# Smaller hand-over pieces, another order of the first loads and of the last block in a hybrid decoder layer with a mixture of experts

**Profiler page.** How to read it: one execution, slowest core, us unless ns; L and a number is a source line. 1 busy time by engine, 2 the same in 40 slices (tenths; PEclk the granted TensorE clock), 3 DMA queues, 4 the chain that set the end, 5 groups by cost and what they waited for, 6 DMA issues and landing times.

```text
span 1791.2 us, 24447 instructions
## 1 busy us (share of the span) xinstructions
PE 1699.7 (95%) x8996; PEld 1486.9 (83%) x8996; DVE 1233.5 (69%) x1991; ACT 914.9 (51%) x1096; POOL 234.4 (13%) x260
## 2 busy tenths in 40 slices
PE   7999999999999999999999986999999999999981
PEld 6999988777999999778998875888888888878771
DVE  5234899964666667634554556989898988888873
ACT  6262121125433344315333335787878787777863
POOL 3100111000000000001001222211111122322210
PEclk9999999999999999999999997999999999999995
DMA  5401222230243223345433338999999999999955
GB/s 194 136 25 72 76 98 101 90 109 35 79 147 109 89 89 103 128 139 170 144 119 154 107 115 310 342 372 364 369 386 379 391 385 393 368 367 389 354 194 198
DMA packets 103342, 366.70 MB, mean 205 GB/s; under 512 B 14430, under 2 KB 57650, under 8 KB 89441
## 3 DMA queue, kind: packets, MB, share of 16 engines
q1 hardware_dynamic: 80352, 308.49, 46.6%
q0 software_dynamic: 22704, 57.12, 9.8%
q10 hardware_dynamic: 208, 0.08, 0.0%
HBM read 324.87 MB, written 61.22 MB: 216 GB/s over the span
## 4 chain that ended last, share of the span: by engine, by line
PE 83%; DMA 8%; DVE 4%; issue 2%; ACT 2%; DVEq 0%; ACTq 0%; SPq 0%; POOLq 0%
PE bank L1002 79%; DMA wraw_down<-in_w_expert_down 5%; DMA wraw_gate<-in_w_expert_gate 1%; PE bank L1415 1%; DVE fbuf L2510 1%; PE bank L1436 1%; ACT wH_down L1504 1%; PE bank L1336 0%; PE bank L1208 0%; PE bank L1011 0%; DVE wL_gate L1921 0%; DMA stage<-xn_scr,kdT 0%; DMA uo<-in_x_prompt 0%; DMA h_scr<-ybuf,kdT 0%; DVE wL_down L1921 0%
## 5 line engine op out<-in xcount | busy, mean ns | idle before, releaser
L1921 DVE TENSOR_TENSOR wL_down<-wraw_down,wH_down 128x2048 fp32r<-128x2048 f32 x72 | 161.8, 2288 | 57.6 <-ACT wH_down L1504 57.6
L1921 DVE TENSOR_TENSOR wL_up<-wraw_up,wH_up 128x2048 fp32r<-128x2048 f32 x72 | 161.6, 2285 | 18.7 <-ACT wH_up L1504 18.7
L1504 ACT ACTIVATE wH_up<-wraw_up 128x2048 fp32r<-128x2048 f32 x72 | 134.1, 1910 | 64.5 <-DMA wraw_up<-in_w_expert_up 50.1
L1921 DVE TENSOR_TENSOR wL_gate<-wraw_gate,wH_gate 128x2048 fp32r<-128x2048 f32 x72 | 161.6, 2285 | 5.5 <-ACT wH_gate L1504 5.5
L2035 DVE SCALAR_TENSOR_TENSOR ybuf<-uo,gwork,ybuf 128x1024 f32<-128x1024 f32 x120 | 153.6, 1280 | 6.1 <-issue 6.1
L1504 ACT ACTIVATE wH_down<-wraw_down 128x2048 fp32r<-128x2048 f32 x72 | 133.9, 1911 | 14.2 <-DMA wraw_down<-in_w_expert_down 13.9
L1504 ACT ACTIVATE stage<-bank 128x512 f32<-128x512 f32 (+4 forms) x63 | 33.4, 545 | 202.2 <-PE bank L1002 195.5
L1504 ACT ACTIVATE wH_gate<-wraw_gate 128x2048 fp32r<-128x2048 f32 x72 | 134.2, 1922 | 2.1 <-DMA wraw_gate<-in_w_expert_gate 2.0
L1002 PE MATMUL bank<-nTH,gateH 128*128 128x352 f32 x384 | 132.1, 344 | 0.6 <-issue 0.6
L1002 PE MATMUL bank<-nTH,slabH 128*128 128x352 f32 x384 | 126.0, 328 | 2.4 <-DVE nTL L1921 1.8
L1002 PE MATMUL bank<-wH_down,hidTH 128*128 128x512 f32 x288 | 114.0, 396 | 12.5 <-DVE hidTL L1921 12.4
(11 more groups left out here) (310 smaller groups left out, 4293.8 us busy)
## 6 DMA issues: line engine op xcount, KB each, us to landing
wraw_gate<-in_w_expert_gate SPq DMA_DIRECT2D x36, 2048.0 KB, 17.5
wraw_up<-in_w_expert_up SPq DMA_DIRECT2D x36, 2048.0 KB, 17.3
wraw_down<-in_w_expert_down SPq DMA_DIRECT2D x36, 2048.0 KB
slab_raw<-in_w_in SPq DMA_DIRECT2D x7, 2048.0 KB, 8.4
gate_scr<-stage POOLq DMA_DIRECT2D x16, 528.0 KB, 4.8
vr_scr<-stage POOLq DMA_DIRECT2D x32, 256.0 KB, 2.3
gate_raw<-in_w_in SPq DMA_DIRECT2D x16, 512.0 KB, 9.1
vrbuf<-vr_scr SPq DMA_DIRECT2D x16, 512.0 KB, 6.9
```

The costliest lines, as they stand in the source:

```text
L1504: return act.activation(out, in_, func, **kw)
L1921: return dve.tensor_tensor(out, x, y, op)
```

**Starting point.**

| what | value |
|---|---|
| median of 3 runs | 1790.14 us (1788.96 to 1792.25) |
| the profiled execution: its own time, its span | 1792.82 us, 1791.2 us |
| TensorE (PE) busy, granted clock | 1699.7 us (95%), 0.977 of full speed |
| VectorE (DVE) busy | 1233.5 us (69%) |
| ScalarE (ACT) busy | 914.9 us (51%) |
| chain that ended last | PE 83%, DMA 8%, DVE 4%, issue 2%, ACT 2% |
| DMA `wraw_down<-in_w_expert_down` in that chain | 5% |
| both halves of the last `add_h` (DVE, from 1066.82 us) | 1.31 us |

**Reference program.**

```python
h = x + (gc * conv_out + gg * gla_out) @ w_out
h = h + hier_moe(rms_norm(h, norm_ffn), ...)
...
def hier_moe(x, ...):
    p_group = softmax(xf @ w_rg + b_rg)
    ...
    top_v, top_i = lax.top_k(e_logits, TOP_K)              # TOP_K = 2
    ...
    xb = xt[row_tok].reshape(n_blocks, ROUTE_BLOCK, D_MODEL)   # ROUTE_BLOCK = 128
    def expert_block(args):
        xblk, e = args
        hidden = jax.nn.silu(xblk @ w_g[e]) * (xblk @ w_u[e])  # 1024 -> 512
        return hidden @ w_d[e]                                 # 512 -> 1024
    yb = lax.map(expert_block, (xb, block_e))
    y = jax.ops.segment_sum(yb * row_wt[:, None], row_tok, num_segments=T)
...
y_prompt = rms_norm(hp, norm_final)
```

**Patch.**

- The down weights are split by quarters (ScalarE and VectorE), and TensorE's down product waits for each quarter, with the quarter as the outer loop; before, by halves, and it waited for all.
- The turned rows are handed over by halves (`xgT_ready`, `xeH_made`, `xe_made`), and gate and up products wait for the halves of rows and weights.
- In the last block the inner rows are turned ahead of the last quarter of the previous down product, and their high and low parts are made before the down weights' parts.
- The two `maybe` of a block on ScalarE and VectorE become one.
- SyncE issues the first load of down weights after the first gather has landed; before, ahead of that wait.
- The first half of `add_h` comes ahead of `take_logits`; in `place` the marks `tok_hot` are made before the wait for the ranks, and `macc` is updated after `slot_made`; the matmul that counts rows comes after the two lists.
- ScalarE makes one small Sqrt before the final normalisation.

```diff
+        W_PARTS = [[slice(q * SLOT // n, (q + 1) * SLOT // n) for q in range(n)] for n in (2, 2, FC)]
...
             load_w(sp, W_UP, 0, 0)
             load_w(sp, W_GATE, 1, 1)
+            sp.wait_ge(xg_loaded[0], 16)
             load_w(sp, W_DOWN, 0, 0)
-            sp.wait_ge(xg_loaded[0], 16)
             load_w(sp, W_UP, 1, 1)
...
             list_last(tok_hot, 0).then_inc(tok_listed, 1)
-            mm(bk[5][:, 0:NE], ones[:, 0:P], macc[:, :], True, True).then_inc(count_ready, 1)
             pe.wait_ge(w_hot_made, NT)
             list_last(w_hot, NE).then_inc(w_listed, 1)
+            mm(bk[5][:, 0:NE], ones[:, 0:P], macc[:, :], True, True).then_inc(count_ready, 1)
...
                 for k in range(KC):
                     last = pe.transpose(bk[k // 4][:, P * (k % 4):P * (k % 4 + 1)], xg[b][:, k:D:KC], ident[:, :])
-                last.then_inc(xgT_ready, 1)
+                    if k % 4 == 3:
+                        last.then_inc(xgT_ready, 1)
...
             def in_product(kind, bank, n, b, done):
-                pe.wait_ge(wL_made[kind], n * 2 + 2)
...
                 for k in range(KC):
+                    if k % 4 == 0:
+                        pe.wait_ge(xe_made, n * 2 + (k // 4 + 1))
+                        pe.wait_ge(wL_made[kind], n * 2 + (k // 4 + 1))
...
-            def out_product(n, b, taken_before):
-                pe.wait_ge(wL_made[W_DOWN], n * 2 + 2)
+            def out_product(n, b, taken_before, between=None):
...
-                for hf in range(2):
-                    cs = slice(hf * 512, (hf + 1) * 512)
-                    for k in range(FC):
+                for k in range(FC):
+                    pe.wait_ge(wL_made[W_DOWN], n * FC + (k + 1))
+                    for hf in range(2):
+                        cs = slice(hf * 512, (hf + 1) * 512)
                         last = mm3(bk[5 + hf], (hidTH[:, k, :], hidTL[:, k, :]), (wh[:, k, cs], wl[:, k, cs]),
                                    k == 0, k == FC - 1)
+                    if between and k == FC - 2:
+                        between()
                 last.then_inc(ed_done, 1)
...
+                def go_on():
+                    x_block(1 - b, nxt)
+                    in_product(W_UP, bk[3], n, b, eu_done)
+                    last_out()
 
                 def flush():
-                    hidden_turned(n)
+                    in_product(W_UP, bk[3], n, b, eu_done)
+                    last_out(lambda: hidden_turned(n))
                     out_product(n, b, n)
...
             def weight_high(kind, s, landed):
                 act.wait_ge(mw_loaded[s][kind], landed)
-                for hf in range(2):
-                    cs = slice(hf * HALF, (hf + 1) * HALF)
+                for cs in W_PARTS[kind]:
                     f(wH[kind][:, cs], wraw[s][kind][:, cs], ACT.Copy).then_inc(wH_made[kind], 1)
...
+                def flush():
+                    act.wait_ge(ed_done, n)
+                    hidden_high(n)
+                    last_y()
+                    weight_high(W_DOWN, b, i * 16 + 16)
+                    take_y(n, b, i * 16)
...
+            f(rstd9[0], eps_t, ACT.Sqrt)
             for t in range(NT):
                 r = rows(t)
                 act.wait_ge(tile_loaded[t], 48)
...
             def place(t):
                 b, r = t % 2, rows(t)
+                if t >= 1:
+                    dve.wait_ge(w_listed, t)
+                for k in range(2):
+                    dve.tensor_scalar(tok_hot[k][0:r, :], mpick[b][0:r, k, :], tok_of[0:r, t:t + 1], None, ALU.mult)
                 dve.wait_ge(rank_ready, t + 1)
...
                 dve.drain().then_inc(slot_made, 1)
+                dve.tensor_tensor(macc[0:r, :], macc[0:r, :], mpick[b][0:r, 2, :], ALU.add)
...
+                add_h(t, 0)
                 if t >= 1:
                     take_logits(t - 1)
-                add_h(t)
+                add_h(t, 1)
...
+                def flush():
+                    hidden()
+                    hidden_low(n)
+                    weight_low(W_DOWN, n, b)
```

More of the change, by code:

```diff
@@ L935, in gather @@
                 if n >= 2:
-                    pool.wait_ge(xgT_ready, n - 1)
+                    pool.wait_ge(xgT_ready, 2 * n - 2)
                 pool.indirect_dma_start(out=xg[n % 2], out_offset=None, in_=xn_scr,
@@ L1444, in out_product @@
                 wh, wl = (x[:, :].rearrange("p (k n) -> p k n", k=FC) for x in (wH[W_DOWN], wL[b][W_DOWN]))
-                for hf in range(2):
-                    cs = slice(hf * 512, (hf + 1) * 512)
-                    for k in range(FC):
+                for k in range(FC):
+                    pe.wait_ge(wL_made[W_DOWN], n * FC + (k + 1))
+                    for hf in range(2):
+                        cs = slice(hf * 512, (hf + 1) * 512)
                         last = mm3(bk[5 + hf], (hidTH[:, k, :], hidTL[:, k, :]), (wh[:, k, cs], wl[:, k, cs]),
                                    k == 0, k == FC - 1)
+                    if between and k == FC - 2:
+                        between()
                 last.then_inc(ed_done, 1)
             def block_products(n, b, nxt, more, first=False):
-                pe.wait_ge(xe_made, n + 1)
                 if not first:
@@ L1458, in block_products, with last_out @@
                     hidden_turned(n - 1)
[L1459 to L1463, removed]
+                def last_out(between=None):
+                    if not first:
+                        out_product(n - 1, 1 - b, n - 1 if not isinstance(n, int) or n >= 2 else None, between)
+                def go_on():
+                    x_block(1 - b, nxt)
+                    in_product(W_UP, bk[3], n, b, eu_done)
+                    last_out()
                 def flush():
-                    hidden_turned(n)
+                    in_product(W_UP, bk[3], n, b, eu_done)
+                    last_out(lambda: hidden_turned(n))
                     out_product(n, b, n)
@@ L1470, in block_products @@
                     flush()
-                elif more is not None:
-                    maybe(pe, more, pe.nop, flush)
+                else:
+                    maybe(pe, more, go_on, flush)
             pe.wait_ge(lists_ready, 1)
@@ L1830, in weight_high @@
                 act.wait_ge(mw_loaded[s][kind], landed)
-                for hf in range(2):
-                    cs = slice(hf * HALF, (hf + 1) * HALF)
+                for cs in W_PARTS[kind]:
                     f(wH[kind][:, cs], wraw[s][kind][:, cs], ACT.Copy).then_inc(wH_made[kind], 1)
             def x_high(n, b):
-                act.wait_ge(xgT_ready, n + 1)
                 for q in range(2):
-                    last = f(xeH[:, b, 4 * q:4 * q + 4, :].rearrange("p k t -> p (k t)"), bk[q], ACT.Copy)
-                last.then_inc(xeH_made, 1)
+                    act.wait_ge(xgT_ready, n * 2 + (q + 1))
+                    f(xeH[:, b, 4 * q:4 * q + 4, :].rearrange("p k t -> p (k t)"), bk[q], ACT.Copy).then_inc(xeH_made, 1)
             def hidden_high(n):
@@ L1869, in next_up, with last_y, go_on @@
                     weight_high(W_UP, 1 - b, after)
-                if nxt:
[L1872 to L1883, removed]
+                def last_y():
+                    if not first:
+                        early = isinstance(n, int) and n < 3
+                        take_y(n - 1, 1 - b, None if early else i * 16 - (16 if b == 0 else 0))
+                def go_on():
+                    next_gate()
+                    next_up()
+                    last_y()
[3 more added lines that the diff above has]
+                    hidden_high(n)
+                    last_y()
+                    weight_high(W_DOWN, b, i * 16 + 16)
+                    take_y(n, b, i * 16)
+                if nxt:
+                    maybe(act, more, go_on, flush)
+                else:
                     flush()
-                elif more is not None:
-                    maybe(act, more, act.nop, flush)
             act.wait_ge(gw_free, NCH + KC + 1)
@@ L2338, in _, with add_h @@
             dve.memset(gl[:, NG:8], -BIG)
-            def add_h(t):
+            def add_h(t, hf):
                 b, r = t % 2, rows(t)
                 ps = slice(0, P) if t < NCH else slice(P - S_T, P)
[L2342 to L2349, removed]
+                if hf == 0:
+                    dve.wait_ge(tile_loaded[t], 32)
+                    if t >= 2:
+                        dve.wait_ge(h_spilled[b], 32 * (t // 2))
+                dve.wait_ge(h_ready, 2 * t + hf + 1)
+                x = hh[t % 3][0:r, 512 * hf:512 * hf + 512]
+                last = tt(x, bk[2 * (t % 2) + hf][ps, :], x, ALU.add)
+                if hf:
+                    last.then_inc(h_made, 1)
             def norm_h(t):
@@ L2369, in place @@
                                              ALU.mult, ALU.add, slotf[0:r, k:k + 1])
[L2370 to L2373, removed]
                 dve.drain()
@@ L2407, in weight_low @@
             def weight_low(kind, n, s):
```

(32 more changed lines are left out.)

**Outcome.** Change in run time: -0.49%.

| what | before | after |
|---|---|---|
| median of 7 runs | 1789.67 us (1786.94 to 1793.64) | 1781.17 us (1776.65 to 1784.9) |
| ratio after to before | | 0.9951, 95% interval 0.9942 to 0.9960 |
| span of the profiled execution | 1791.2 us | 1778.4 us |
| TensorE (PE) busy | 1699.7 us | 1696.6 us |
| chain that ended last: PE, DMA | 83%, 8% | 89%, 4% |

By the ratio, which goes over all runs, the change makes the kernel faster by 8.8 us (0.0049 of 1790), within 7.2 and 10.4; the two medians differ by 8.5 us. The two spans differ by 12.8 us, but 3.0 us of that arise ahead of all code that the change touches: the first load of gate weights is issued at 936.85 us before and at 933.87 us after.

The account below looks back on a forecast made before the run. The prediction took TensorE or the DMA engines to bound the kernel between first and last block, with gains at the two ends: 4 + 3.7 + 1 + 1 = 9.7 us, so 1780.4 us, range 1775 to 1786.5.

Parts of the forecast that it names:

- The middle brings little: Between first and last block: TensorE or the DMA engines are full, so the change can bring little; no gain counted.
- The start: Before the first gate product: 3.8 us from an earlier product, 1 us ahead of the gather; 4 us of 4.8 counted.
- Halves: At the first gate product: half of the rows' low part (0.65 us) is enough for it to start, near 1089.3 us.
- The last block: Before the last down product: idle 8.17 us falls to about 4, 4.2 won less 0.5 for the turning put before it.
- The term for the clock: At the last down product: its 7.90 us, part of it at half clock, may shrink by 1 us.
- The table load: At the end of the kernel: ScalarE's table load of 1.28 us leaves the chain, of which 1.0 us is counted.
- The strongest way to the other side: Expert stage: late down load idles DMA engines before the gather, later loads land some 5 us later; 1792 us, no chance given.

**Why the prediction was right in its sum and wrong in several of its terms.**

**The cause.** The kernel is 8.8 us faster by the ratio (0.9951; the medians are 1789.67 and 1781.17 us) because TensorE waits less at the two ends of its 36 blocks of expert work: in the trace its first gate product comes 4.57 us earlier, counted from the first load of gate weights, and its idle time ahead of the last down product falls from 8.17 to 4.05 us. With the down weights cut in halves again and the old order of the last block the kernel took 1785.10 us (ratio 0.9972), and with only the first down load put back ahead of the first gather 1784.17 us (ratio 0.9964). The sum was forecast as 9.7 us (1780.4); the distances in the traces give 9.8 and the medians 8.5. That the sum came out so near is luck in part. Forecast were 4 us at the start, 3.7 us of idle time at the last block, 1 us from its clock and 1 us from a table load of ScalarE, and nothing in between. Measured were 4.57, 4.12 and 0.55 us, nothing from the table load, and 1.37 us in between that nobody had counted; the two stretches behind the last product were 0.79 us longer.

**The middle brings little: right, with a remainder.** The forecast was that between the ends TensorE or the DMA engines are full, so that smaller pieces win nothing. The windows from 1140 us on (busy time of PE, its weight loads, DVE, ACT and POOL, granted clock, DMA share, GB/s), before:

```profile
1140.00:1480.00 340.00, 340.00 (x1610) 285.08 (x1609) 301.90 (x193) 273.46 (x229) 54.48 (x38) 1.00 0.99 376
1480.00:1640.00 160.00, 156.80 (x733) 128.47 (x732) 134.97 (x86) 120.89 (x102) 40.09 (x18) 1.00 0.99 377
```

and after:

```profile
1140.00:1480.00 340.00, 340.00 (x1610) 285.14 (x1609) 302.75 (x230) 274.54 (x267) 50.88 (x38) 1.00 0.99 378
1480.00:1640.00 160.00, 157.95 (x742) 130.68 (x741) 139.87 (x107) 124.88 (x124) 33.58 (x18) 1.00 1.00 380
```

TensorE has no gap for 340 us, then small ones while the DMA engines stay at 0.99 to 1.00: the weights arrive late, and the chain of waits before the change passes there through loads of down weights such as this one (start us, us, what):

```profile
1484.44 23.21 DMA wraw_down<-in_w_expert_down
```

VectorE and ScalarE carry 37 and 38 more instructions in the first stretch for about 1 us more of busy time each, and TensorE's 1,610 matmuls don't notice. From the first gate product to the idle time ahead of the last down product the changed kernel is 1.37 us shorter. Two more kernels with the same code in this stretch but for one turning, one without the small Sqrt and one with the order of the last block put back, were shorter than before by 3.1 and 1.4 us, so the spread is larger than the remainder. It sits in TensorE's small waits: between 1125 and 1730 us they add up to 4.8 us before the change, to 3.0 us after it, and to 2.1 and 3.1 us in these two kernels. Which edit makes them smaller is open.

**The start: right in its terms, and more of it was kept.** Forecast were 3.8 us because the first product would follow the low part of the first gate weights more closely, and 1 us ahead of the gather, of which 4 would be kept. That low part was ready at 1084.14 + 4.49 = 1088.63 us before and at 1080.39 + 4.49 = 1084.88 us after, and the product started 4.46 us behind it before and 0.66 us after: 3.80 us won, as forecast. Counted from the first load of gate weights the low part is ready 0.77 us earlier, against 1 us forecast. The gather itself is issued 1.43 us earlier, but VectorE begins the low part 2.76 us after that issue instead of 2.10. No run put back the edits ahead of the gather; the seven traces with them have 143.7 to 143.8 us from that load to the gather's issue, against 145.2 before. All 4.57 us were kept up to the last block. The DMA engines show why the gather had been slow. Before, they are full when it is issued at 1082.04 us:

```profile
1076.00:1080.00 4.00, 0.71 (x5) 0.51 (x5) 2.67 (x18) 3.33 (x3) 0.97 (x1) 0.50 1.03 424
1080.00:1084.00 4.00, 2.52 (x10) 2.19 (x10) 1.69 (x12) 0.47 (x1) 1.65 (x2) 0.50 0.99 259
```

After, with the gather issued at 1077.63 us, they have run dry:

```profile
1074.00:1078.00 4.00, 1.52 (x8) 1.19 (x8) 2.15 (x18) 2.45 (x2) 0.37 (x1) 0.50 0.65 228
1078.00:1082.00 4.00, 2.56 (x11) 2.39 (x12) 2.21 (x5) 0.00 (x0) 3.08 (x4) 0.50 0.28 61
```

The gather then lands in 3.3 us instead of 6.41; the forecast had put it at 4.5, an estimate that no row backs. With the down load put back it took 7.91 us and the first product came 2.7 us later. The Trainium skill, "DMA: Bandwidth & Descriptors", section "Issuing engines are not separate DMA queues", says that DMAs started by different engines end on the same 16 DMA engines and interleave there; the traces agree, as the gather is issued by GpSimd and the loads by SyncE, and the load put back made it take 7.91 us instead of 3.3. Once it lands in 3.3 us the gather is no longer the last thing waited for; as forecast, the start is then set by the low part of the gate weights on VectorE (1080.39 + 4.49 us) and the first half of the rows' low part behind it.

**Halves: won at the first product, lost at the first down product.** The forecast let the first product start after half of the rows' low part, 0.65 us sooner than after both halves. It does (0.6 us), and the second gate product no longer waits 2.1 us. But up to the first down product VectorE sets the pace, so the wait moves there: 2.83 us instead of 0.8. TensorE's granted clock then drops: it is 0.68 from 1116 to 1120 us, a mean over times at half clock (1.2 GHz) and at full clock (2.4 GHz), while before the change it stayed at 1.00 after a wait of 0.8 us. The chain (start us, us, what), 48 matmuls from that product on, with halves:

```profile
1115.45 12.61 PE bank L1003 x48
```

and with the turned rows handed over as a whole, all else the same:

```profile
1117.62 11.42 PE bank L1003 x48
```

That is 1.2 us lost against the 0.5 us that the first down product was ahead (37.8 and 38.3 us after the gather's issue). All six traces with halves have a wait of 2.67 to 2.83 us there and 12.6 to 12.8 us for these matmuls; the two without have 0.8 us and 11.3 to 11.4. With the hand-over for the whole the kernel took 1782.37 us, ratio 0.9958 (0.9946 to 0.9971), no measurable difference.

**The last block: right in its total, by two misses that cancel.** Forecast were 4.2 us less idle time ahead of the last down product, 0.5 us lost to the turning of the inner rows, which is put before it, and 1 us from the clock: 4.7 us. Measured were 4.12 us, nothing lost, and 0.55 us: 4.67 us. The turning takes 0.47 us but costs nothing, because it stood ahead of the idle time before the change too. Its row before the change (start us, us) ends at 1740.73 us, where the 8.17 us of idle time begin:

```profile
1740.10 0.63 PE L1436 MATMUL bank<-ident,ybuf 128*128 128x128 f32 x4
```

After the change it only stands ahead of the last six matmuls of the previous down product instead of behind them, so TensorE does the same work up to the idle time. The two parts of the change depend on one another: with both undone 8.04 us of idle time are left, the new order alone, with halves of the weights, leaves 6.06, quarters alone leave 7.46, both 4.05. In the old order the low part of the inner rows stands on VectorE behind all pieces of the down weights, so that cutting these finer frees only 0.6 us. The term for the clock was counted at about twice its size, 1 us for 0.55: behind 8.17 us of idle time the granted clock was 0.50 from 1748 to 1752 us, but even 4.05 us are followed by half clock. In the timeline after, the starts of the products are 0.43 us apart, twice the usual 0.23:

```profile
1736.91 0.63 PE L1003 MATMUL bank<-wH_down,hidTH 128*128 128x512 f32 x1
1737.34 0.63 PE L1003 MATMUL bank<-wL_down,hidTH 128*128 128x512 f32 x1
1737.77 0.63 PE L1003 MATMUL bank<-wH_down,hidTL 128*128 128x512 f32 x1
```

**The table load: wrong.** With the small Sqrt ahead of the final normalisation ScalarE loads its function table while it idles, and not between the first Square and the first Sqrt. The forecast counted 1.0 us of the load's 1.28 us, because it stood in the chain of waits. It left the chain, and the last normalised tile came earlier by as much, but the end did not. Windows of the last stretch after (DMA share and GB/s are the last two columns):

```profile
1761.00:1764.00 3.00, 0.00 (x0) 0.00 (x0) 2.84 (x6) 2.86 (x7) 0.00 (x0) 0.50 1.03 416
1770.00:1773.00 3.00, 0.00 (x0) 0.00 (x0) 2.44 (x3) 0.73 (x3) 0.00 (x0) 0.50 1.02 416
```

The 16 DMA engines are full from the loads of `h` to the last stores, so a tile that is ready sooner waits in the queue. From issue to landing the last store took, before:

```profile
out_y_sample<-fbuf SPq DMA_DIRECT2D x1, 128.0 KB, 3.9
```

and after:

```profile
out_y_sample<-fbuf SPq DMA_DIRECT2D x1, 128.0 KB, 5.4
```

From the first Square to the end of the span it took 20.2 us before and 20.5 us after, and 20.7 us in the changed kernel without the small Sqrt, which took 1781.47 us (ratio 0.9948 against 0.9951). The Trainium skill, "ScalarE: Activation LUTs", section "What ACT_TABLE_LOAD costs", gives about 1283 ns for a table load and about 1380 ns more for a drain, 2.66 us in all. The traces agree with the first, 1.28 us, and show no second: without the load between them the first normalised tile comes 1.88 us after the first Square instead of 3.16, 1.28 us sooner. That is the duration and not the price; were it the price, hiding it would have made the kernel 1.28 us faster.

**The strongest way to the other side did not come.** It was that the DMA engines, idle ahead of the gather, would miss that time later, as they bound the middle: 1792 us. They do fall to a share of 0.28 from 1078 to 1082 us. But with the load ahead of the gather again the kernel took 1784.17 us, more and not less; its stretch from the first product to the idle time at the last block was 0.7 us shorter, which is inside the spread of that stretch. The later loads are issued by TensorE's progress, so an earlier first product starts them earlier too: the next load of gate weights is issued 8.1 us after the first product before the change and 8.5 us after it.

**What to carry to other kernels.**

At the end of a chain of blocks, look at the order on the engine that makes the operands: a small piece that the product needs (here 0.69 us) must not stand behind large ones (4.6 us), and only then do finer pieces pay. A load that isn't needed for many microseconds can be issued behind a small transfer that all wait for. Before a duration in the chain of waits is counted as gain, look at the DMA share of that stretch: where it was 1.0 here, an engine's step in the chain was taken out and the end stayed. Ask too whether work that is put ahead of a wait did not already stand there.

**What the runs showed of the hardware.**

- A gather of 128 rows (512 KB) landed 3.3 us after its issue on nearly idle DMA engines, and after 6.4 to 7.9 us with 2 MB loads queued.
- TensorE at full clock fell to half clock after idle times of 2.67 to 2.83 us (six traces) and of 4.05 us, in the trace after the change in the latter case with the third product, and not after 0.83 us and 2.11 us.
- A table load of ScalarE took 1.28 us, and in the trace before the next instruction started 0.02 us behind its end.
- Cutting 2,048 columns in two cost ScalarE and VectorE little: 2 x 1.05 us against 1.91 us, and 2 x 1.22 us against 2.29 us.
